# Dealing the next tile's squares over the up projection, with a reordered start and more staging pieces

### Which function is being tuned?

```python
# D_MODEL 1024, SEQ 4096, BATCH 8, D_FF 2816, 256 memory tokens
def rmsnorm(x, g):
    r = rsqrt(mean(x * x, axis=-1) + EPS)
    return x * r * g
def swiglu(h, w1, w3, w2):
    return (silu(h @ w1) * (h @ w3)) @ w2
x = x + 0.5 * swiglu(rmsnorm(x, ffn1_norm), ffn1_w1, ffn1_w3, ffn1_w2)
x = x + hybrid_mixer(rmsnorm(x, mix_norm), ...)   # gated linear attention, causal pooling, gated merge
x = x + cross_attention(rmsnorm(x, xa_norm), rmsnorm(mem, mem_norm), wq, wk, wv, wo)
x = x + 0.5 * swiglu(rmsnorm(x, ffn2_norm), ffn2_w1, ffn2_w3, ffn2_w2)
return rmsnorm(x, final_norm)
```

### What does the change do?

The first weight transfer now waits for the second piece of x instead of the first, and the second one for the last piece. There are 19 staging pieces instead of 13. The scaling of the pool mix moves from the last memory block to the second. At the end of the mixer and of cross attention the first chunk's norm adds seven squares instead of eight on GpSimd, and is finished one group earlier; the second chunk's adds four instead of five. In cross attention the second chunk's normalised x is written in two steps instead of three, ahead of the division of the tile before. In the second feed-forward the sixteen squares of the next tile's two chunks are emitted one by one behind the groups of the up projection, from the second pair on, where they used to be emitted in the down projection. A third sum buffer holds the second chunk's.

```diff
-NMST = 13
+NMST = 19
@@ tail_hook
-            if s == 1 and gi == 2:
+            if s == 1 and gi == 1:
                 n0.ones()
                 n0.stat()
-            if s == 1 and 4 <= gi <= 7:
-                n0.apply(2 * gi - 8, 2 * gi - 6)
+            if s == 1 and 3 <= gi <= 6:
+                n0.apply(2 * gi - 6, 2 * gi - 4)
@@ ffn
-    def ffn(l, x_in, hooks, nxt, between=()):
+    def ffn(l, x_in, hooks, nxt, between=(), drip=()):
         S.label = f"ffn{l}/p1"
+        drip = list(drip)
         pairs = [(0, 1), (2, 3), (4, 5), (6, 7), (8, 9), (10,)]
...
                         if s == 0 and j == (3 if between else 0):
                             run_deferred()
+                        if pi >= 1 and drip:
+                            drip.pop(0)()
@@ memory blocks
-    def pool_fold():
+    def mem_rest():
+        mnorm.rest()
         S.op("dve", lambda e: e.tensor_tensor(
             out=pms[:], in0=pmf[:], in1=small[:, O_PSCALE:O_PSCALE + 4].unsqueeze(2).to_broadcast([128, 4, 128]),
             op=ALU.mult), CB + pmf_b, pms_b)
+
+    def pool_fold():
         st, sbuf = wload(wupb_d)
@@ xattn
             scores_exp(i)
+            if i < 2:
+                n1.apply((0, 5)[i], (5, 8)[i])
             if i >= 1:
                 finish(i - 1)
-            if i < 3:
-                n1.apply((0, 3, 6)[i], (3, 6, 8)[i])
@@ start
     load_chunk(0, 1)
-    wpre(("ffn", 0, 0), w13_d[0][0], [xin[0][1][0]])
-    wpre(("ffn", 0, 1), w13_d[0][1])
+    wpre(("ffn", 0, 0), w13_d[0][0], [xin[0][1][1]])
+    wpre(("ffn", 0, 1), w13_d[0][1], [xin[0][1][7]])
     load_chunk(1, 2, queue="pool")
@@ second feed-forward
         if not last:
-            na, nb_ = first_norm(0), first_norm(1)
-            hooks[(0, 1)].append(na.sq_all)
-            hooks[(0, 4)] += [na.rest, nb_.sq_all]
-            hooks[(0, 7)].append(nb_.rest)
-        ffn(1, None, hooks, (lambda idx: ffn_pre(0) if idx == 4 else None) if not last else (lambda idx: None))
+            na, nb_ = first_norm(0), first_norm(1, tk=2)
+            drip = [lambda n=n, kc=kc: n.sq(kc) for n in (na, nb_) for kc in range(8)]
+            hooks[(0, 1)].append(na.rest)
+            hooks[(0, 4)].append(nb_.rest)
+        ffn(1, None, hooks, (lambda idx: ffn_pre(0) if idx == 4 else None) if not last else (lambda idx: None),
+            drip=drip if not last else ())
```

More of the change, by code:

```diff
@@ L233, in build_program @@
     uhalo_b = Buf("uhalo")
-    ARENA = 102 * 1024
+    ARENA = 103 * 1024
     arena = sb("arena", [128, ARENA // 4], F32)
@@ L259, in build_program @@
     acc2 = [ov(f"acc{i}", 90 + 2 * i, [128, SUB], F32) for i in range(2)]
-    tot2 = [ov(f"tot{i}", 94 + i, [128, SUB], BF16) for i in range(2)]
+    tot3 = [ov(f"tot{i}", (94, 95, 102)[i], [128, SUB], BF16) for i in range(3)]
     sqt4 = [ov(f"sqt{i}", 96 + i, [128, SUB], BF16) for i in range(4)]
@@ L293, in build_program @@
     mhT, mhT_b = ov("mhT", 46, [128, 8, MEM], BF16)
-    mst = [ov(f"mst{i}", 50 + i if i < 5 else 85 + i, [128, 512], BF16) for i in range(NMST)]
+    mst = [ov(f"mst{i}", 50 + i if i < 5 else 85 + i if i < 15 else 31 + i, [128, 512], BF16) for i in range(NMST)]
     xs = [ov(f"xs{i}", 73 + 8 * i, [128, SLOT_ELEMS], BF16) for i in range(2)]
@@ L362, in build_program, with __init__ @@
     class Norm:
-        def __init__(self, src, sbufs, w, goff, dst, dbufs, k, bank=None, chain=8, raws=None):
+        def __init__(self, src, sbufs, w, goff, dst, dbufs, k, bank=None, chain=8, raws=None, tk=None):
             self.src, self.sbufs, self.w, self.goff, self.dst, self.dbufs = src, sbufs, w, goff, dst, dbufs
             self.acc, self.acc_b = acc2[k]
-            self.tot, self.tot_b = tot2[k]
+            self.tot, self.tot_b = tot3[k if tk is None else tk]
             self.bank, self.chain, self.raws, self.n = bank, chain, raws, 0
@@ L963, in mixer @@
         S.label = "mix/out"
-        nx1 = xnorm(O_G_XA, 1, bank=4, chain=5)
+        nx1 = xnorm(O_G_XA, 1, bank=4, chain=4)
         def ev_o(si, m, s, bk, bb):
@@ L971, in mixer @@
         proj_multi([wo0, wo1], 4, 8, lambda kc, s: mg[:, kc, sl(s)], lambda s: [mg_b[kc * 2 + s] for kc in range(8)],
-                   ev_o, hook=tail_hook(xnorm(O_G_XA, 0), nx1))
+                   ev_o, hook=tail_hook(xnorm(O_G_XA, 0, chain=7), nx1))
         return nx1
@@ L983, in xattn, with scores_mm @@
         vos = [pre_issued.pop(("vo", half)) for half in range(2)]
-        def scores_mm(i):
+        def scores_mm(i, hps=(0, 1)):
             tk = slice(i * 128, (i + 1) * 128)
-            for hp in range(2):
+            for hp in hps:
                 bk, bb = psum_at((i % 3) * 2 + hp)
@@ L1028, in transp @@
                                                func=AF.Copy), [bb], [PT_b[i]])
-        nx1 = xnorm(O_G_FFN2, 1, chain=5)
-        hook = tail_hook(xnorm(O_G_FFN2, 0, bank=6), nx1)
+        nx1 = xnorm(O_G_FFN2, 1, chain=4)
+        hook = tail_hook(xnorm(O_G_FFN2, 0, bank=6, chain=7), nx1)
         obanks = itertools.cycle([0, 1, 2, 3, 4, 5])
@@ L1044, in xattn @@
         for i in range(8):
-            scores_mm(i)
+            scores_mm(i, (0,))
             if i == 0:
@@ L1050, in xattn @@
                 S.label = "xa/scores"
+            scores_mm(i, (1,))
             scores_exp(i)
+            if i < 2:
+                n1.apply((0, 5)[i], (5, 8)[i])
             if i >= 1:
                 finish(i - 1)
-            if i < 3:
-                n1.apply((0, 3, 6)[i], (3, 6, 8)[i])
             if i >= 2:
@@ L1089, in build_program @@
         if t == 0:
-            mb = [mnorm.sq_all, mnorm.rest] + mem_blocks()
+            mb = [mnorm.sq_all, mem_rest] + mem_blocks()
         nx0, nx1 = xnorm(O_G_MIX, 0), xnorm(O_G_MIX, 1, chain=7)
```

### What does the profiler show before the change?

How to read it: one execution, slowest core, us unless ns; L and a number is a source line. 1 busy time by engine, 2 the same in 40 slices (tenths; PEclk the granted TensorE clock), 3 DMA queues, 4 the chain that set the end, 5 groups by cost and what they waited for, 6 DMA issues and landing times.

```text
span 3178.2 us, 42884 instructions; the slowest of 8 cores (3163.8 to 3178.2 us)
## 1 busy us (share of the span) xinstructions
PE 3087.7 (97%) x15031; PEld 1445.8 (45%) x15334; DVE 1206.0 (38%) x1880; ACT 952.9 (30%) x1637; POOL 506.4 (16%) x573
## 2 busy tenths in 40 slices
PE   5989999999999999999999999999999999999998
PEld 1544454444444454444444445444444444544443
DVE  2222753621421374552242156363242226536212
ACT  3221452521311253351221135243132114525211
POOL 0002111300400221120220112022041021113002
PEclk9999999999999999999999999999999999999999
DMA  7686543253663634333384364234348345422534
GB/s 151 98 157 113 95 80 106 61 96 69 114 129 67 105 65 85 117 67 73 68 163 79 58 107 91 57 120 79 63 80 170 60 78 98 80 67 47 95 70 102
DMA packets 56784, 292.31 MB, mean 92 GB/s; under 512 B 5632, under 2 KB 11136, under 8 KB 32256
## 3 DMA queue, kind: packets, MB, share of 16 engines
q0 software_dynamic: 39024, 251.35, 43.7%
q1 hardware_dynamic: 17552, 38.21, 3.6%
HBM read 495.78 MB, written 22.02 MB: 163 GB/s over the span
## 4 chain that ended last, share of the span: by engine, by line
PE 91%; DVE 3%; DMA 3%; issue 2%; ACT 1%; SPq 0%; POOL 0%; DVEq 0%; ACTq 0%; POOLq 0%
PE psum_all L106 90%; DVE sb_hT L412 2%; DMA vo_s<-ov_mst 1%; DMA ov_xin<-x 1%; PE psum_all L122 1%; DMA sb_slot<-w_in 1%; DMA wpb_s<-ov_mst 0%; SPq L134 0%; POOL ov_acc L388 0%; DMA sb_slot<-ffn_w 0%; DVE sb_xT L968 0%; DVE ov_pwA L719 0%; DVE sb_xT L523 0%; DVE sb_xT L412 0%; DVE ov_kT L686 0%
## 5 line engine op out<-in xcount | busy, mean ns | idle before, releaser
L106 PE MATMUL psum_all<-sb_hT,sb_slot 128*128 128x512 bf16 x7508 | 1680.8, 380 | 19.9 <-DVE sb_hT L412 8.4
L106 PEld LDWEIGHTS psum_all<-sb_hT,sb_slot 128*128 128x128 bf16 x7680 | 749.3, 98 | 914.0 <-issue 27.5
L106 PE MATMUL psum_all<-ov_gated,sb_slot 128*128 128x512 bf16 x2759 | 611.1, 380 | 6.1 <-DMA sb_slot<-ffn_w 2.6
L506 DVE TENSOR_TENSOR ov_gated<-psum_all,ov_sl 128x512 bf16<-128x512 f32 x352 | 243.4, 692 | 905.3 <-PE psum_all L106 863.1
L503 ACT ACTIVATE ov_sl<-psum_all 128x512 bf16<-128x512 f32 x352 | 210.2, 597 | 932.3 <-PE psum_all L106 871.6
L106 PEld LDWEIGHTS psum_all<-ov_gated,sb_slot 128*128 128x128 bf16 x2816 | 275.9, 98 | 337.5 <-issue 8.4
L134 POOL DMA_DIRECT2D sb_slot<-ffn_w x176 | 94.8, 540 | 1425.6 <-PE psum_all L106 1355.4
L381 ACT ACTIVATE ov_sqt<-sb_xT 128x512 bf16<-128x512 f32 x224 | 140.0, 629 | 505.9 <-DVE sb_xT L527 200.0
L388 POOL TENSOR_TENSOR ov_acc<-ov_acc,ov_sqt 128x512 f32<-128x512 f32 x196 | 234.3, 1196 | 320.5 <-ACT ov_sqt L381 313.3
L106 PE MATMUL psum_all<-sb_slot,sb_hT 128*128 128x512 bf16 x1001 | 234.2, 379 | 8.5 <-DVE sb_hT L412 4.2
L412 DVE SCALAR_TENSOR_TENSOR sb_hT<-sb_xT,sb_small,ov_rstd 128x512 bf16<-128x512 f32 x192 | 141.4, 795 | 27.9 <-ACT ov_rstd L406 27.9
(11 more groups left out here) (138 smaller groups left out, 2007.0 us busy)
## 6 DMA issues: line engine op xcount, KB each, us to landing
sb_slot<-ffn_w POOLq DMA_DIRECT2D x88, 1024.0 KB, 9.8
sb_slot<-ffn_w POOLq DMA_DIRECT2D x88, 704.0 KB, 7.1
sb_slot<-w_in POOLq DMA_DIRECT2D x40, 1024.0 KB, 14.2
out<-sb_xT SPq DMA_DIRECT2D x14, 1024.0 KB, 14.1
ov_xin<-x SPq DMA_DIRECT2D x12, 1024.0 KB, 13.1
sb_slot<-w_up_a POOLq DMA_DIRECT2D x8, 1024.0 KB, 13.6
sb_slot<-w_mix_out POOLq DMA_DIRECT2D x8, 1024.0 KB, 12.3
sb_slot<-kq_s POOLq DMA_DIRECT2D x8, 1024.0 KB, 5.1
```

What stands on the lines that cost most here:

```text
L106: ("ins", (lambda e, o=o, l=l, r=r, st=st, sp=sp: e.matmul(o, l, r, start=st, stop=sp)), i == n - 1)
L506: S.op("dve", lambda e, b3=b3, slt=slt, j=j, s=s: e.tensor_tensor(out=gated[:, j, sl(s)], in0=b3[:], in1=slt[:], op=ALU.mult), [bb3, slb[0 ...
```

### How fast was the old version?

| | |
|---|---|
| time of two runs, us | 3174.03 and 3437.1 |
| profiled execution, us | 3179.92, span 3178.2 |
| spans of the eight cores, us | 3163.8 to 3178.2 |
| TensorE (PE) busy, us | 3087.7 (97%) |
| VectorE (DVE), ScalarE (ACT), GpSimd (POOL) busy | 38%, 30%, 16% |
| PE on the chain that ended last | 91% |
| PE waited at the start for squares of x (`ov_rawa`), us | 24.6 |
| PE waited for normalised x (`sb_hT`), us | 13.0, of them 6.3 in the first 100 us |
| PE waited for `ov_pms`, the scaled pool mix, us | 7.9, once |
| weight load of 1024 KB, issue to landing, 645 to 720 us | 8.1 |

### What was expected?

TensorE was taken to bound the kernel, busy 97% of the span. Six new waits cost about 70 us, less 17 to 20 us of gains: some 50 us on about 3177, so 3228 us, 3190 to 3250 in 8 of 10 cases.

### Did it help?

Run time went up by 2.2%.

The changed kernel takes 1.0215 times as long as the kernel before, 95% interval 1.0203 to 1.0227: some 68 us more on about 3176 us. The profiled execution took 3243.69 us, with spans of 3223.4 to 3242.2 us over the cores, against 3179.92 us before. Some runs of every kernel here are disturbed by a state of the chip in which the cores of a die run at a lower clock, and the ratios leave these runs out.

A forecast was written before the change was run, and what follows sets the result against it.

The forecast's parts named there:

- The step that foresaw it: Second up projection: third and fourth pair's weight loads queue behind additions of squares on GpSimd, leave 0.7 us late, land 8 to 10 us later.
- The reading: Trace of the kernel before, second up projection: loads for third and fourth pair went out at 661, 682 and 689 us.
- The term for one wait: Second up projection: TensorE stands 9 to 10 us, plus 2.7 us of clock loss, twice per tile in three tiles; about 70 us.
- The step that failed: Gains from the rest of the change, taken off the loss from the six waits: 17 to 20 us.
- the earlier norms: Waits for normalised x: earlier norms win perhaps 4 us, and extra ones matmuls take about 3 back.
- The new start: Kernel start: x's first chunk shares less with weights, which wins 6 of the 24.6 us waited there.
- the wait for the pool mix: TensorE's 7.9 us wait for the pool mix goes, with its clock loss, for a gain of about 10 us.
- little to win in the down projection: Down projection, where the squares used to be emitted: they left little wait to win; no gain counted.
- The way in which it could have ended on the other side: GpSimd's queue: loads might go ahead of the additions after all; then only the gains stay, 3158 us.

### Why the direction was right and the size short

**The main cause of the loss is the order on GpSimd's queue.** The weight loads of the second feed-forward are issued there, and the change puts eight additions of squares ahead of the third pair's loads and eight ahead of the fourth pair's. Each group of eight follows, one by one, the groups of the pair that TensorE is working on, so the loads leave when that pair is done. TensorE then stands for 9.9 to 11.8 us, twice in each of three tiles, 65.5 us on the profiled core, the slowest. With the same squares dealt in the same places, but the loads emitted one pair earlier, the waits vanish, and the kernel takes 0.9978 of the time before (0.9953 to 1.0004) instead of 1.0215. With the dealing taken out it takes 1.0003 (0.9986 to 1.0021); with half of it, one wait per tile and 3210.74 us; with the dealing alone on the kernel before, 1.0215 (1.0198 to 1.0233). That squares between the Silus on ScalarE, or additions on GpSimd beside the transfers, cost the loss is ruled out by the kernel that emits the loads earlier, as it has both.

**The step that foresaw it held.** The prediction read from the trace of the kernel before that the loads ran ahead of TensorE, and put their issue in the changed kernel 0.7 us behind the end of the pair and the landing 8 to 10 us later. The trace of the changed kernel has the issue 1.2 us behind the end of the second pair (677.0 to 678.2 us) and the landing 10.3 us later. The reading gave the times 661, 682 and 689 us to the third and fourth pair; by the order of the program they are two loads of the fourth and one of the fifth, and the third pair's left at 632.12 and 654.39 us. The loads ran further ahead than it says, which changes nothing in the sum.

The Trainium skill, in "DMA: Bandwidth & Descriptors", section "Anatomy of one DMA — SWDGE (gpsimd) path", states that a wait on a semaphore is served by the sequencer that issues, before the transfer is handed over; the trace of the kernel before agrees, as GpSimd stood for 20.19 us, on TensorE's account, ahead of the load that it issued at 682.02 us. In the changed kernel the additions' waits do the same to the loads behind them: the two loads leave at 678.23 us, behind an addition that began at 677.13 us. The same section of the Trainium skill has a fit for one transfer, 2.0 us and the bytes at 436 GB/s, which gives an estimate of 6.8 us for the 2.1 MB that such a load reads. Here such a load took 8.1 us in the kernel before, and the first pair in the changed kernel 10.3 and 14.6 us; the measurement decides.

**The term for one wait was about right.** It was put at 9 to 10 us of standing and 2.7 us of lost clock, 70 us for six. Measured were 9.9 to 11.8 us and 1.6 to 3.0 us, together some 78 us on the profiled core. The profiled executions with and without the loads emitted earlier are some 74 us apart. The dealing alone cost 68 us net (1.0215 on the kernel before), because the dealing also wins something, some 9 us by the kernel that emits the loads earlier, which the prediction put at nothing; that 68 lies so near to 70 is in part luck.

**The step that failed is the sum of the gains.** The prediction took 17 to 20 us off for the other parts of the change, and so came to 3228 us, with the greater chance within 2%. Measured, the other parts are worth nothing together: without the dealing the kernel takes 1.0003 of the time before. That is the difference between the predicted 50 us and the measured 68. Its terms:

- The term that had the wrong sign is the earlier norms. They were put at a gain of 4 us, less 3 for extra matmuls with the matrix of ones. In truth they lose 3.0 us per tile, about 10 us in the kernel: 1.0003 with them against 0.9972 without (squares in the down projection in both). Both priced items came out about as said: the short waits for normalised x behind the first tile fell from 4.5 to 1.0 us on the profiled cores, and sixteen extra matmuls of 0.22 us are 3.5 us. What the prediction put at nothing is what the norms now stand in front of. VectorE writes their pieces ahead of the division of the scores, which costs TensorE a new wait of 2.1 us in every tile, 8.3 us in all. In 20 of 32 cases it is followed by a stretch of lower granted clock (0.51 in the 3 us behind it, on the profiled core with the squares put back), in which sixteen matmuls take 5.0 to 5.3 us instead of 3.62.
- The new start was put at 6 us, and the wait for the pool mix, with its clock loss, at 10. Together with the staging they are worth some 9 us when kept alone: 0.9972 (0.9959 to 0.9985). In the mean of the cores the second chunk's first matmul came 9.6 us earlier (47.2 instead of 56.7 us), more than was forecast, and the wait for the pool mix, 6.2 us in the mean and 7.9 on the profiled core, is gone. But the down projection that follows gave part back: its waits on weights went from 0.4 to 5.8 us in the mean.
- The prediction saw little to win in the down projection by taking the squares out of it. With the loads emitted earlier the kernel with the dealing takes 3169.93 us in the median, and without the dealing 3178.98 us: some 9 us won. TensorE's three waits at the change of chunk there, 5.3 us on the profiled core of the kernel before, are gone; the rest of the 9 us was not followed. In the changed kernel this gain is buried under the waits on weights.

**The way in which it could have ended on the other side** was that the loads might go ahead of the additions after all. They do not by themselves. When the program emits them there, the median is 3169.93 us, some 7 us under the kernel before (0.9978), where the prediction named 3158 us, 19 under it: there too the gains were put too high.

### What carries over to other kernels?

An engine that issues prefetches in its own program order must not get work that follows the consumer of these prefetches: here sixteen small additions of 1.2 us per tile, on an engine that was 16% busy, cost the kernel 2%. Before dealing work out over a stage, list what stands behind it on the same queue, and emit the loads first; here that was three lines. When a piece of work moves ahead on any engine, price what it now stands in front of, not only the wait that it shortens.

### What did the runs show of the hardware?

Two loads of 1024 KB that left together landed after 10.3 and 14.6 us in the first tile, where loads that left some 7 us or more apart in the same stage of the kernel before took 8.1 us in the median. In the second and third tile the first of such a pair landed after 8.7 us, and the wait was 9.89 instead of 11.77 us.

A wait of TensorE of 2.07 us was followed by a granted clock of 0.51, all but the lower of its two levels, on some cores and by no fall on others: with the squares put back, sixteen matmuls behind it took 5.0 to 5.3 us in 20 of 32 cases and 3.62 us in the rest. Behind the waits of 9.9 to 11.8 us in the changed kernel the clock was at 0.50 to 0.60 in the next 4 us each time.

The start differs between cores that run the same program. In the kernel before the first up projection began at 23.68 us on one core and at 31.98 us on another; in the changed kernel the cores lay between 18.88 and 23.42 us. A head start read from one core's trace is therefore not that of the kernel.
